# Reordered products, wider streams and other load portions in the opening groups of a hybrid decoder layer

### What is the reference?

```python
def memory_kv(mem, norm_mem, wk, wv, k_norm):       # 256 memory tokens
    mn = rms_norm(mem, norm_mem)
    k = rms_norm((mn @ wk).reshape(B, N_MEM, X_HEADS, X_HD), k_norm)   # wk is 2048 x 512
    ...
def trunk_layer(x, ...):
    h = rms_norm(x, p['norm_mix'])
    proj = h @ p['w_in']                            # 2048 x 4360
    qk_m, v_m, o_m, ig, fg, q_a, k_a, v_a = jnp.split(proj, idx, axis=-1)   # ig, fg: 4 columns each
    ...                                             # mLSTM, windowed attention, w_out
    x = x + cross_attend(rms_norm(x, p['norm_x']), mem_k, mem_v, ...)
    u = rms_norm(x, p['norm_ffn']) @ p['w_up']
    x = x + jnp.square(jax.nn.relu(u)) @ p['w_down']
```

### What does the change do?

Four things are done in the opening groups, and a few small jobs are moved.

- The memory keys are formed by `key_chunk`: a chunk holds two row tiles of all 512 columns rather than four of 256, the tokens stand, 512 columns stream, and both groups' eight chunks sum into two banks. Its products go by halves: first those that need only `whi` and the high activation, then those with `wlo`, last those with the low activation.
- Group 2 (`first_chunk`) goes by halves in the same order.
- The memory is loaded in parts of 2, 2, 4, 4 and 4 tiles, and x is loaded and halved later in the chunk order.
- The eight gate columns go by plain 32-bit products of x itself with gain-scaled gate weights, in four 32-column strips of the array that are summed by one more product (`gates_sum`), in place of 32 products of the halves of x. They stand ahead of `norm_x`.
- The square of the window keys is made a chunk earlier; the convolution taps of the last two tiles come two chunks later, and at chunk 51 two VectorE jobs come behind the eviction of the group.

```diff
+MEM_PARTS = (0, 2, 4, 8, 12, 16)
+MEM_PART = (0, 0, 1, 1) + 4 * (2,) + 4 * (3,) + 4 * (4,)
...
-    out = tiles(w["wk_x"][0], every, range(0, XW, CW))
+    out = [w["wk_x"][0][r:r + 2 * P] for r in range(0, D, 2 * P)]
...
-        wg_raw = sb("wg_raw", [P, 2, 96])
-        wgx = sb("wgx", [P, 2, 160], F32R)
+        wg_raw = sb("wg_raw", [P, 2 * MH * KT + 24])
+        wgx = sb("wgx", [P, 2 * MH * KT + 24])
...
+            def mem_load(n):
+                kt = slice(*MEM_PARTS[n:n + 2])
+                load(memT[:, kt, :], ins["memT"][:, kt, :], sem["mem_in"][n])
+
+            def x_load(n):
+                kt = slice(CK * n, CK * n + CK)
+                load(xT[:, kt, :], ins["xT"][:, kt, :], sem["x_in"][n])
+
             for b in range(4):
                 chunk(b, ins["stream"][b], None)
-                load(memT[:, CK * b:CK * b + CK, :], ins["memT"][:, CK * b:CK * b + CK, :], sem["mem_in"][b])
+                if b < 3:
+                    mem_load(b)
             for b in range(4):
                 chunk(b, ins["stream"][RING + b], b + 1)
-                load(xT[:, CK * b:CK * b + CK, :], ins["xT"][:, CK * b:CK * b + CK, :], sem["x_in"][b])
-                if b == 1:
-                    load(wg_raw[:, :, :], ins["gates"], sem["wg_in"])
+                if b < 2:
+                    mem_load(3 + b)
+                else:
+                    x_load(b - 2)
+                if b == 2:
+                    load(wg_raw[:, :], ins["gates"], sem["wg_in"])
             for c in range(2 * RING, 4 * RING):
                 chunk(c % RING, ins["stream"][c], c - RING + 1)
                 j = c - 2 * RING
+                if j < 2:
+                    x_load(2 + j)
...
-        for kt in range(12, KT):
-            beside[0].append(("mem_prep", kt))
+        for kt in range(6, KT):
+            beside[kt // 2 - 3].append(("mem_prep", kt))
         for kt in range(KT):
-            beside[2 + kt // 2].append(("x_prep", kt))
+            beside[4 + (kt + 1) // 3].append(("x_prep", kt))
...
-        for c, what in ((12, "norm_x"), (12, "gates_mm"), (13, "gates_a"), (14, "gates_ln"), (15, "gates_b"),
+        for c, what in ((12, "gates_mm"), (12, "gates_parts"), (12, "norm_x"), (13, "gates_sum"), (13, "gates_a"), (14, "k_square"), (14, "gates_ln"), (15, "gates_b"),
...
-            at = 4 * QKM + 4 + 8 * (ct // 2) + ct % 2
+            at = 4 * QKM + 4 + 8 * (ct // 2) + ct % 2 + 2 * (ct // 6)
...
+            def key_chunk(c):
+
+                pe.wait_ge(sem["hi_done"], c + 1)
+                for i, (w, a) in enumerate(((whi, act_hi[1]), (wlo, act_hi[1]), (whi, act_lo[1]))):
+                    if i == 1:
+                        pe.wait_ge(sem["chunk_split"], c + 1)
+                    for k in range(2):
+                        kt = 2 * c + k
+                        if i != 1:
+                            pe.wait_ge(sem[("mem_hi", "mem_lo")[i // 2]], kt + 1)
+                        wk = w[:, c % RING, 2 * k:2 * k + 2, :].rearrange("p a b -> p (a b)")
+                        for j in range(2):
+                            m = mm(G[2 + j][:, :], a[:, kt, j * P:(j + 1) * P], wk, kt == 0 and i == 0,
+                                   kt == KT - 1 and i == 2)
+                            if kt == KT - 1 and i == 2 and j == 0:
+                                m.then_inc(sem["tile0_done"], 2)
+                m.then_inc(sem["chunk_used"], 1)
+
+            def first_chunk(c, t, src, first, last, tokens, kt0, each):
+
+                pe.wait_ge(sem["hi_done"], c + 1)
+                s = c % RING
+                if first and t + 1 >= GB:
+                    pe.wait_ge(sem["tile_out"], t + 2 - GB)
+                for i, (w, a) in enumerate(((whi, act_hi[src]), (wlo, act_hi[src]), (whi, act_lo[src]))):
+                    if i == 1:
+                        pe.wait_ge(sem["chunk_split"], c + 1)
+                    for k in range(CK):
+                        kt = kt0 + k
+                        if each and i != 1:
+                            pe.wait_ge(sem[each[i // 2]], kt + 1)
+                        beg, end = first and k == 0 and i == 0, last and k == CK - 1 and i == 2
+                        for j in range(2):
+                            g = G[(t + j) % GB]
+                            if tokens:
+                                m = mm(g[:, 0:CW], a[:, kt, j * P:(j + 1) * P], w[:, s, k, :], beg, end)
+                            else:
+                                m = mm(g[:, 0:NT], w[:, s, k, j * P:(j + 1) * P], a[:, kt, :], beg, end)
+                            if end and j == 0:
+                                m.then_inc(sem["tile0_done"], 1)
+                m.then_inc(sem["chunk_used"], 1)
+
             def norm_x():
 
                 pe.wait_ge(sem["cst_in"], 16)
@@ -583,13 +646,17 @@
 
             def gates_mm():
 
-                pe.wait_ge(sem["dve_once"], before["wg_split"] + 3)
-                for kt in range(KT):
-                    half, k = divmod(kt, 8)
-                    w = wgx[:, half, MH * k:MH * k + P]
-                    for i, a in enumerate((act_hi, act_lo)):
-                        m = mm(M[1][:, 0:NT], w, a[0][:, kt, :], kt == 0 and i == 0, kt == KT - 1 and i == 1)
+                pe.wait_ge(sem["dve_once"], before["wg_ready"] + 2)
+                for r in range(4):
+                    for j in range(4):
+                        kt = 4 * r + j
+                        m = mm(M[1][32 * j:32 * j + 32, 0:NT], wgx[:, 2 * MH * kt:2 * MH * kt + 32], xT[:, kt, :],
+                               r == 0, r == 3)
                 m.then_inc(sem["pe_once"], 1)
+
+            def gates_sum():
+                pe.wait_ge(sem["dve_once"], before["g_parts"] + 1)
+                mm(M[1][0:64, 0:NT], cst[:, C_GATE:C_GATE + 64], nsq[:, :]).then_inc(sem["pe_once"], 1)
...
-                chunk(c, 2 * g, 1 if g < KVA else 0, c % 4 == 0, c % 4 == 3, g < KVA, kt0=CK * (c % 4), each=each)
+                if g < KVA:
+                    key_chunk(c)
+                elif g == KVA:
+                    first_chunk(c, 2 * g, 1 if g < KVA else 0, c % 4 == 0, c % 4 == 3, g < KVA, CK * (c % 4), each)
+                else:
+                    chunk(c, 2 * g, 0, c % 4 == 0, c % 4 == 3, kt0=CK * (c % 4))
...
-                for kt in range(CK * c, CK * c + CK):
+                for kt in (2 * c, 2 * c + 1):
                     mem_prep(kt)
...
-                copy(wgx[:, :, 0:64], wg_raw[:, :, 0:64]).then_inc(sem["dve_once"], 1)
-                dve.wait_ge(sem["dve_once"], now("wg_split"))
-                copy(wgx[:, :, 128:160], wg_raw[:, :, 64:96]).then_inc(sem["dve_once"], 1)
-                dve.wait_ge(sem["dve_once"], now("wg_split"))
-                tt(wgx[:, :, 64:128], wg_raw[:, :, 0:64], f32(wgx[:, :, 0:64]), SUB).then_inc(sem["dve_once"], 1)
-                dve.wait_ge(sem["dve_once"], now("wg_split"))
+                n = 2 * MH * KT
+                tt(wgx[:, 0:n].rearrange("p (k g) -> p k g", k=KT), wg_raw[:, 0:n].rearrange("p (k g) -> p k g", k=KT),
+                   gcol[:, 0:KT].unsqueeze(2).to_broadcast([P, KT, 2 * MH]), MUL).then_inc(sem["dve_once"], 1)
+                dve.wait_ge(sem["dve_once"], now("wg_ready"))
...
+            def gates_parts():
+                dve.wait_ge(sem["pe_once"], before["gates_pre"] + 1)
+                copy(nsq[:, :], M[1][:, 0:NT]).then_inc(sem["dve_once"], 1)
+                dve.wait_ge(sem["dve_once"], now("g_parts"))
+
             def gates_a():
                 ig, z, nz, e, ln, lf, b, g, gs, seg, res = (grow[:, r, :] for r in range(11))
-                dve.wait_ge(sem["pe_once"], before["gates_pre"] + 1)
+                dve.wait_ge(sem["pe_once"], before["gates_sum"] + 1)
...
-                tt(res, M[1][64:64 + MH, 0:NT], rstd[64:64 + MH, :], MUL).then_inc(sem["dve_step"], 1)
-                dve.wait_ge(sem["dve_step"], now())
-                tt(ig, ig, res, ADD).then_inc(sem["dve_step"], 1)
...
+                late = ("swa_out", "conv_gate") if c == 4 * (QKM + 5) + 3 else ()
                 for what in beside[c]:
-                    if what[0] in do:
+                    if what[0] in do and what[0] not in late:
                         do[what[0]](*what[1:])
-                if c % 4 == 3 and c // 4 != KVA or c == 4 * KVA + 4:
+                if c % 4 == 3 and c // 4 not in (0, KVA) or c == 4 * KVA + 4:
...
-                            copy(kvm[:, j, q * CW:(q + 1) * CW], g[:, 0:CW]).then_inc(sem["tile_out"], 1)
+                            copy(kvm[:, j, :], g[:, :]).then_inc(sem["tile_out"], 2)
...
+                for what in beside[c]:
+                    if what[0] in late:
+                        do[what[0]](*what[1:])
...
```

More of the change, by code:

```diff
@@ L76 @@
 C_HEAD = C_SEL + ND
-C_END = C_HEAD + 34
+C_GATE = C_HEAD + 34
+C_END = C_GATE + 64
 R_SINKB, R_SINKD, R_BG, R_M0C, R_N0 = 115, 131, 133, 135, 143
@@ L111, in constants @@
     c[i, C_HEAD + 2 + i // HD] = 1
+    for j in range(4):
+        for r in range(2 * MH):
```

(50 more changed lines are left out.)

### What did one profiled run look like?

One profiled execution on the slowest core, in us unless ns is written; L12 is line 12 of the kernel. 1 busy time (PEld: TensorE's weight loads), 2 busy tenths in 40 slices (PEclk: granted clock), 3 DMA queues, 4 the chain that ended last, 5 costly groups with the idle time before them and its releaser, 6 DMA issues.

```text
span 1334.8 us, 27600 instructions
## 1 busy us (share of the span) xinstructions
PE 1318.9 (99%) x10144; PEld 1297.6 (97%) x10144; DVE 854.6 (64%) x1316; ACT 633.9 (47%) x922; POOL 110.8 (8%) x155
## 2 busy tenths in 40 slices
PE   7999999999999999999999999999999999999999
PEld 7999998999999989999999999999999999999999
DVE  7667888766766478566564656655656655556664
ACT  7675675678444466343332443333434333344332
POOL 0022000200523102000001000001000001000000
PEclk9999999999999999999999999999999999999999
DMA  9985544765756955765547645557654556754554
GB/s 379 324 225 186 158 151 142 218 189 190 300 161 187 292 208 180 269 221 171 171 159 291 228 158 169 168 167 260 242 175 156 173 171 237 281 159 157 174 167 155
DMA packets 77692, 272.72 MB, mean 204 GB/s; under 512 B 8604, under 2 KB 17644, under 8 KB 75952
## 3 DMA queue, kind: packets, MB, share of 16 engines
q1 hardware_dynamic: 59184, 215.49, 47.9%
q0 software_dynamic: 18304, 56.31, 12.8%
q10 hardware_dynamic: 144, 0.09, 0.0%
HBM read 259.11 MB, written 13.77 MB: 204 GB/s over the span
## 4 chain that ended last, share of the span: by engine, by line
PE 91%; DVE 5%; DMA 2%; ACT 1%; issue 1%; SPq 0%; DVEq 0%; ACTq 0%
PE g L548 86%; PE m L548 4%; DMA raw<-in_stream 1%; DVE wlo L1510 1%; DVE arena L1496 1%; DVE arena L1493 1%; ACT arena L1017 1%; DVE b_lo L1496 0%; DMA arena<-in_memT 0%; ACT whi L1035 0%; PE m L753 0%; PE m L724 0%; DVE small L1771 0%; PE m L779 0%; DVE a_lo L1496 0%
## 5 line engine op out<-in xcount | busy, mean ns | idle before, releaser
L1510 DVE TENSOR_TENSOR wlo<-raw,whi 128x1024 fp32r<-128x1024 f32 x388 | 474.0, 1231 | 307.8 <-ACT whi L1035 291.7
L1035 ACT ACTIVATE whi<-raw 128x1024 fp32r<-128x1024 f32 x388 | 408.5, 1059 | 466.9 <-PE g L548 415.9
L548 PE MATMUL g<-a_hi,whi 128*128 128x288 f32 x1632 | 353.6, 298 | 0.0
L548 PE MATMUL g<-a_lo,whi 128*128 128x288 f32 x1632 | 349.4, 295 | 0.0
L548 PE MATMUL g<-a_hi,wlo 128*128 128x288 f32 x1632 | 348.4, 295 | 0.0
L548 PE MATMUL g<-b_hi,whi 128*128 128x288 f32 x1344 | 289.3, 297 | 0.0
L548 PE MATMUL g<-b_lo,whi 128*128 128x288 f32 x1344 | 288.0, 295 | 0.0
L548 PE MATMUL g<-b_hi,wlo 128*128 128x288 f32 x1344 | 286.4, 294 | 0.0
L548 PEld LDWEIGHTS g<-a_hi,whi 128*128 128x128 f32 x1632 | 261.0, 188 | 3.4 <-issue 2.6
L548 PEld LDWEIGHTS g<-a_hi,wlo 128*128 128x128 f32 x1632 | 261.7, 187 | 0.0
L548 PEld LDWEIGHTS g<-a_lo,whi 128*128 128x128 f32 x1632 | 261.5, 188 | 0.0
(11 more groups left out here) (187 smaller groups left out, 774.8 us busy)
## 6 DMA issues: line engine op xcount, KB each, us to landing
raw<-in_stream SPq DMA_DIRECT2D x388, 512.0 KB, 3.6
arena<-v_scratch POOLq DMA_DIRECT2D x8, 2048.0 KB, 12.3
arena<-in_state_C POOLq DMA_DIRECT2D x16, 512.0 KB, 8.2
arena<-in_kdT POOLq DMA_DIRECT2D x8, 512.0 KB, 9.7
arena<-in_cache_mem_v POOLq DMA_DIRECT2D x8, 512.0 KB, 10.1
out_s_C<-arena POOLq DMA_DIRECT2D x8, 512.0 KB, 4.2
arena<-in_xT SPq DMA_DIRECT2D x4, 576.0 KB, 8.5
arena<-in_memT SPq DMA_DIRECT2D x4, 512.0 KB, 7.2
```

Of the source, the lines that this page charges most:

```text
L548: return pe.matmul(out, lhsT, rhs, start=start, stop=stop, skip_group_check=True)
L1035: act.activation(whi[:, s], raw[:, s], ACT.Copy).then_inc(sem["hi_done"], 1)
L1510: dve.tensor_tensor(wlo[:, s], raw[:, s], f32(whi[:, s]), SUB).then_inc(sem["chunk_split"], 1)
```

### How fast was the old version?

| | |
|---|---|
| median of 3 runs | 1335.33 us (1335.14 to 1336.3) |
| the profiled execution: its own time, its span | 1336.54 us, 1334.8 us |
| PE busy | 1318.9 us (99%), 10144 matmuls |
| DVE, ACT busy | 854.6 us (64%), 633.9 us (47%) |
| granted TensorE clock, mean | 0.999 |
| chain that ended last | PE 91%, DVE 5%, DMA 2%, ACT 1% |
| DMA share, 10 to 50 us | 1.02 to 1.03 |

### What was predicted before the run?

The prediction took TensorE to set the end nearly everywhere, unless the loads give a saving back. It summed 1335.3 - 6.0 (gates) + 0.6 (extra sum) - 1.0 (moved jobs) = 1328.9 us, between 1325.3 and 1332.8.

### Faster or slower?

New time over old: 1.0053, so slower.

The changed kernel takes 1342.38 us (median of 6 runs, 1341.15 to 1343.69) where the kernel before takes 1335.33: a ratio of 1.0053, 95% interval 1.0043 to 1.0063. It is 7 us slower, outside the predicted range of 1325.3 to 1332.8 us and on the other side of the kernel before. The profile of the kernel before shows one of its longer executions (1336.54 us, mean granted clock 0.999): of 74 later ones 68 show 1.000 and took at most 1336.16 us, and the six with 0.999 at least 1336.29, so the two traces lie 5.6 us apart and the medians 7.

A forecast was written before the change was run, and what follows sets the result against it.

The forecast's parts named there:

- First product 1.6 us sooner: Opening: a half-size first memory part and no wait for low halves start TensorE about 1.6 us sooner; not counted in the sum.
- Half a microsecond from 512-column products: Memory keys: 96 products of 512 columns in place of 192 of 256 save about half a microsecond; not counted.
- The bytes ahead of chunk 12 stay the same, so the sum of squares starts near 50.4 us again: Chunk 12: unchanged bytes ahead keep the start of the sum of squares of x near 50.4 us, against 50.59 before.
- Gates in four strips, about 2.4 us, overlapping: Gate products at chunk 12: strips overlap, so 32 records of 288 columns cost about 2.4 us.
- The named rival: Gate strips run one after another at half clock, 16.6 us from about 47.5; kernel 1343 us; chance of slower 0.05.
- TensorE going on 6.0 us sooner behind the sum of squares and staying ahead: Chunk 12: gate products put ahead fill the wait; TensorE goes on near 51.1 us, some 6.0 us sooner, and keeps it.
- Extra sum 0.6 us: Gates: the one more product that sums the four strips costs 0.6 us.
- Moved jobs about 1 us: Value turns: moved convolution and eviction jobs may save about 1 of the 1.6 us wait.

### Why was the prediction wrong?

The main cause of the slower time is a pause of 7.33 us in TensorE before group 2 (the first group behind the memory keys), at 31.3 to 38.65 us, with 16 products at a granted clock of 0.52 behind it (3.86 us, where 16 take 2.14 at the rate of the next 8). It comes from a wait that no longer guards anything: group 2 waits for the eviction of the keys, though these have moved to other banks. Before, the keys' first group was evicted at 24.83 us, long before group 2; now both are evicted together, and the copy stands in VectorE's order behind the low half of chunk 10. With that wait alone taken out the kernel took 1336.91 us instead of 1342.38. With also the load queue's wait for the memory's halves moved two chunks later it took 1333.62; this is called the eased kernel below. So 8.8 of the 13.5 us between forecast and result are these two waits. Most of the other 4.7 us is the gain of the gate products, put 3.6 us too high.

- First product 1.6 us sooner: right, 1.50 us. Half a microsecond from 512-column products: right at the full rate, where four of 512 take 0.93 us and eight of 256 take 0.956, some 0.6 us over the 24 such groups. It does not show in the total, since the keys took 24.8 us against 24.4: the first products run at half rate, for 5.25 us in the trace of after and 3.1 in that of before. This stretch differs between executions (about 4.5 us in the kernel before with only the gates changed; about 3.3 in the changed kernel with the bank wait out, where the keys took 24.0 us).
- "The bytes ahead of chunk 12 stay the same, so the sum of squares starts near 50.4 us again": this is the step that failed. It started at 58.62 us. The bytes were the same, but two waits in the order were not looked at: TensorE's for the eviction, and the load queue's for the memory's low halves, which the change had put off from about 19.2 to 24.36 us. With both eased the sum started at 50.28 us, so the step holds for the loads themselves, and the earlier start is lost there as the prediction said.
- Gates in four strips, about 2.4 us, overlapping: right, 2.08 us for 32 records. The named rival, strips one after another at 16.6 us, did not happen; the slower outcome came by a way that was not named.
- TensorE going on 6.0 us sooner behind the sum of squares and staying ahead: mis-sized, a second step that failed. In the eased kernel chunk 13 (the first behind the gates) does start 6.3 us sooner than in the trace of before (50.63 against 56.92), but the turn of the window keys only 3.4 us (70.0 against 73.4), since TensorE waits 1.8 us there for VectorE and the extra sum takes 0.6. The old gate products had hidden that chain. And they are not as dear as the 6.50 us read from the trace. With the old gates put back into the changed kernel, where no wait stood ahead of them, the sum of squares and the gates held TensorE for 4.7 us at the full clock, against 6.3 in the trace of before, counted in the same way. That trace shows an execution with a mean granted clock of 0.999, where 68 of 74 others show 1.000, so by their clocks this 1.6 us was not there to be gained in most of them. Put alone into the kernel before, the new gates were worth 1.8 us of the 5.4 forecast (6.0 less the extra sum). When the turns alone were put later, or the keys' norm alone ahead, the wait moved to the reversal (4.4 and 1.6 us); with turns, reversal and gate columns put later, it was gone and the kernel took 1331.82 us.
- Extra sum 0.6 us: right (62.48 to 63.11 us). Moved jobs about 1 us: right at their place; the wait at the value turns falls from 1.6 to 0.4 us and the distance to the kernel before from 6.8 to 5.7. But a new wait of 0.9 us stands at 119 us, and with the old gates put back into the eased kernel the medians show no gain (1335.82 against 1335.34 us), so that these jobs shorten the whole kernel is not shown.

Two pages of the Trainium skill bear on this. "DMA: Bandwidth & Descriptors", section "Anatomy of one DMA — SWDGE (gpsimd) path", says that DMA engines do not wait on semaphores and that such waits stand on the issuing sequencer; the section describes the path through GpSimd, and the queue here is SyncE's. The trace agrees: one wait of 7.2 us in the issuing queue held back every load behind it, and the DMA share fell to 0.73. "TensorE: Matmul & The Clock Gate", section "HAM oscillation — how this bites in real kernels", says that a wait for a load lets the clock fall, so that the next products start at half of it; behind the pause the trace agrees, with 16 products at a granted clock of 0.52.

What stays open: the eased kernel's trace is 3.4 us shorter than that of before and its median 2.1. Most of the difference is that the trace of before is 0.9 us above the median of the kernel before in the runs that the eased kernel was compared with (1336.54 against 1335.68) and that of the eased kernel 0.4 us below its own (1333.23 against 1333.62). Why the clock falls in some executions of a kernel and not in others is not settled. The pause was 9.15 us in the changed kernel with the old gates: there the keys ended 0.8 us sooner (their first products left the half rate earlier) and the eviction began 1.0 us later (38.87 against 37.85 us), behind weights that had landed later; why they did was not tried.

### What carries over to other kernels?

When results move to other banks, go over every wait that guarded the old ones: a wait that guards nothing still ties its engine to the slowest queue behind the semaphore. When work on the bounding engine is cut, look at the chain of the other engines that this work had been hiding; the gain ends where that chain does, and moving one of its jobs only moves the wait, until its consumers are moved too. Before a cost is read from one profiled execution, compare that execution's time and mean clock with the others. Before counting a load as unchanged because its bytes are, follow the issuing queue's waits, in order, against when they are now fulfilled.

### What did the runs show of the hardware?

- The clock: after 7.33 us of idle time 16 products of 288 columns took 0.241 us each, at a granted clock of 0.52 (the level of 1.2 GHz), and the next ones 0.134 (2.4 GHz). In the trace of the kernel before, a wait of 2.20 us was followed by a mean granted clock of 0.83 from 50 to 60 us; in the eased kernel, where the gates fill that wait and 0.68 us remains, it stayed at 1.00.
- The length of the wait alone does not tell whether the clock falls: with the sum of squares put ahead of the gate strips in the eased kernel, a wait of 2.78 us was followed by a granted clock of 1.00 from 50 to 60 us, and other executions of that kernel show a lower mean (0.997) and took 1336.7 to 1337.7 us. With the bank wait out alone, three waits of 0.62, 0.44 and 0.88 us were followed by 0.66 from 43 to 48 us.
- The start: TensorE's first products ran at half rate for 3.1 us in the kernel before (7.87 to about 11.0) and for 5.25 in the changed kernel (6.37 to 11.6). With the same key products as before and only the gates changed it was about 4.5 us, so the difference is not the change's alone. The profile's granted clock reads 1.00 in this stretch all the same; that it is the clock is not shown by it.
- Four strips of 32 columns, 32-bit: 32 records of 288 columns in 2.08 us, 0.065 each, close to the 0.067 that 64 records of 257 columns took in the kernel before.
